# Squares of x on ScalarE, a halo split in two pieces, first units read in halves, and a new order of the first phase

## What was changed

- The squares of x move from GpSimd to ScalarE, after its roundings of x; VectorE still adds them up. GpSimd has no work left in the first phase besides constants.
- The halo was scaled and rounded in eight pieces of 126 columns on ScalarE, and its rest taken in eight on VectorE. Now VectorE scales half of it at a time into `halo32`, ScalarE rounds that half, VectorE subtracts: two pieces each.
- Units 0, 1 and 2 are read in two transfers of 256 KB, and the first half has a semaphore of its own. The transfers are issued in a new order.
- Two more matmuls on the constant stand ahead of the third tile of unit 0 (`FILL`).
- The first steps of ScalarE and VectorE are now part of the sorted list, and the list `MOVED`, which orders the whole first phase, has new entries.

```diff
--- before.py
+++ after.py
@@ -71,6 +71,7 @@
 
 WARM_UPS = 9
 WARM_AGAIN = 5
+FILL = {2: 2}
 
 
 def unit_columns(u):
@@ -121,32 +122,40 @@
 
 START = (0, 2, 1, 3)
 
-BIAS_AFTER = 1
-
 X_STEP = 2
-START_LOADS = (("w", 0), ("x", 0), ("x", 1), ("w", 1), ("x", 2), ("x", 3), ("halo", 0), ("w", 2))
-START_DATA = ((0, 0), 0, 1, (0, 1), 2, 3, (1, 0), (1, 1), 4, 5, 6, 7, 8, 9, 10, 11, (2, 0), 12, 13, 14, 15, (2, 1))
+START_LOADS = (("half", 0), ("x", 0), ("half", 1), ("x", 1), ("half", 2), ("x", 2), ("half", 3), ("x", 3),
+               ("halo", 0), ("half", 4), ("half", 5))
+
+START_HI = (("half_hi", 0), ("x_hi", 0), ("x_hi", 1), ("copy_rows", 0), ("half_hi", 1), ("x_hi", 2), ("x_hi", 3),
+            ("half_hi", 2), ("half_hi", 3), ("x_hi", 4), ("x_hi", 5), ("x_hi", 6), ("x_hi", 7), ("square_x", 0),
+            ("square_x", 1), ("halo_hi", 0), ("half_hi", 4), ("halo_hi", 1), ("half_hi", 5), ("square_x", 2),
+            ("square_x", 3), ("square_halo", 0))
+
+START_REST = (("half_rest", 0), ("x_rest", 0), ("x_rest", 1), ("copy_halo_bias", 0), ("half_rest", 1), ("x_rest", 2),
+              ("x_rest", 3), ("half_rest", 2), ("half_rest", 3), ("x_rest", 4), ("x_rest", 5), ("x_rest", 6),
+              ("x_rest", 7), ("halo_scale", 0), ("halo_scale", 1), ("halo_rest", 0), ("half_rest", 4),
+              ("halo_rest", 1), ("half_rest", 5), ("make_gains", 0))
 
 
 MOVED = {
...
 }
 
 
@@ -157,6 +166,8 @@
               for u in range(HALVED, U_OUT + SLOTS)]
     steps += [(EARLY_REST[u] if u in EARLY_REST else 2 * u - LATE_REST[u >= 14], "weight_rest", u)
               for u in range(HALVED, U_OUT + SLOTS - 1)]
+    for start in (START_HI, START_REST):
+        steps += [(place * 0.1 - 10, name, n) for place, (name, n) in enumerate(start)]
     steps += [(time, name, 0) for time, name in OTHER_STEPS]
     steps += [(time, "evacuate", s) for s, time in EVACUATED.items()]
     for n, (squared, summed) in enumerate(HEAD_STEPS):
@@ -243,6 +254,7 @@
         x_gains = sb("x_gains", [P, KD + KD * TX])
         x_own = x_gains[:, KD:KD + KD * TC].rearrange("p (k t) -> p k t", k=KD)
         x_halo = x_gains[:, KD + KD * TC:].rearrange("p (k t) -> p k t", k=KD)
+        halo32 = sb("halo32", [P, KD, HX])
         h = sb("h", [P, KD, T])
         u_hi = sb("u_hi", [P, KD, TX], F32R)
         u_lo = sb("u_lo", [P, KD, TX], F32R)
...
@@ -416,6 +430,9 @@
         def half_columns(half):
             return slice(half * HALF, (half + 1) * HALF)
 
+        def half_tiles(half):
+            return slice(half * KD // 2, (half + 1) * KD // 2)
+
         def logits_of(a):
 
             if ATTENTION[a] is None:
@@ -456,8 +473,10 @@
                 sp.dma_start(out[:, d * OWN:(d + 1) * OWN], h[:, d, FFN_HALO:T]).then_inc(out_stored, 16)
 
             for kind, n in START_LOADS:
-                if kind == "w":
-                    load(n)
+                if kind == "half":
+                    u, half = divmod(n, 2)
+                    sp.dma_start(w_raw[:, u, half_columns(half)], w_main[u][:, half_columns(half)]) \
+                      .then_inc(w_loaded[u] if half else w_half_loaded[u], 16)
                 elif kind == "x":
                     part = slice(KD + n * X_STEP * TC if n else 0, KD + (n + 1) * X_STEP * TC)
                     sp.dma_start(x_gains[:, part], x[:, part]).then_inc(x_loaded[n], 16)
@@ -497,13 +516,6 @@
             pool.memset(halo_table, 0.0).then_inc(table_zeroed, 1)
             pool.memset(mean_branch[:, :], 1.0 / CONV_WIDTH)
             pool.memset(mean_eps[:, :], EPS / D_MODEL).then_inc(consts_set, 1)
-            for n in range(KD // X_STEP):
-                pool.wait_ge(x_loaded[n], 16)
-                tiles = slice(n * X_STEP, (n + 1) * X_STEP)
-                pool.tensor_tensor(x_square[:, tiles, HX:], x_own[:, tiles, :], x_own[:, tiles, :], ALU.mult) \
-                    .then_inc(x_squared, 1)
-            pool.wait_ge(halo_loaded, 16)
-            pool.tensor_tensor(x_square[:, :, 0:HX], x_halo, x_halo, ALU.mult).then_inc(x_squared, 1)
             for u in range(UNITS):
                 if not rest_on_vector(u):
                     weight_rest(pool, u, rest_by_pool, POOL_STEP)
@@ -516,6 +528,10 @@
                 pe.matmul(o, hi, a_hi, start=first, stop=False)
                 pe.matmul(o, hi, a_lo, start=False, stop=False)
                 return pe.matmul(o, lo, a_hi, start=False, stop=last)
+
+            def keep_warm(times):
+                for _ in range(times):
+                    pe.matmul(psum[:, STAT_BANK, 0:P], mean_model[:, :], mean_model[:, :], start=True, stop=True)
 
             def weight(u, k):
                 return [w[:, u % SLOTS, k * P:(k + 1) * P] for w in (w_hi, w_lo)]
@@ -549,9 +565,11 @@
                     pe.wait_ge(*rest_done(s))
                 for k in range(half * KD // 2, (half + 1) * KD // 2):
                     if s == 0:
+                        if half == 0 and k in FILL:
+                            keep_warm(FILL[k])
                         pe.wait_ge(x_split, k + 1)
                     if s == T_K:
-                        pe.wait_ge(halo_split, k + 1)
+                        pe.wait_ge(halo_split, 1 + k // (KD // 2))
                     mm = passes(o, *weight(s, k), u_hi[:, k, o0:], u_lo[:, k, o0:], k == 0, k == KD - 1)
                 if half == 1:
                     mm.then_inc(unit_done, 1)
@@ -695,8 +713,7 @@
                     mm.then_inc(unit_done, 1)
 
             pe.wait_ge(mean_set, 1)
-            for _ in range(WARM_UPS):
-                pe.matmul(psum[:, STAT_BANK, 0:P], mean_model[:, :], mean_model[:, :], start=True, stop=True)
+            keep_warm(WARM_UPS)
             for name, n in FIRST_PHASE:
                 if name == "project":
                     project(n // 2, n % 2)
@@ -706,8 +723,7 @@
                     statistic(ST_MIX, mean_model[:, :], square_sum[:, :], TX)
                 elif name == "bias":
                     make_bias()
-                    for _ in range(WARM_AGAIN):
-                        pe.matmul(psum[:, STAT_BANK, 0:P], mean_model[:, :], mean_model[:, :], start=True, stop=True)
+                    keep_warm(WARM_AGAIN)
                 elif name == "head_stat":
                     if n == 0:
                         pe.wait_ge(fixed_loaded, 16)
@@ -747,7 +763,7 @@
                 act.activation(w_hi[:, u % SLOTS, 0:n], w_raw[:, u % RAW_SLOTS, 0:n], ACT.Copy).then_inc(w_hi_done, 1)
 
             def half_hi(u, half):
-                act.wait_ge(w_loaded[u], 16)
+                act.wait_ge(w_loaded[u] if half else w_half_loaded[u], 16)
                 part = half_columns(half)
                 act.activation(w_hi[:, u, part], w_raw[:, u, part], ACT.Copy) \
                    .then_inc((first_half_hi_done, w_hi_done)[half], 1)
@@ -760,15 +776,19 @@
                 act.activation(into, into, ACT.Exp, scale=-0.5).then_inc(rstd_ready, 1)
 
             def x_hi(k):
-                if k >= KD:
-                    act.wait_ge(halo_loaded, 16)
-                    k -= KD
-                    act.activation(u_hi[:, k, 0:HX], x_halo[:, k, :], ACT.Copy, scale=x_gains[:, k:k + 1]) \
-                       .then_inc(halo_hi_done, 1)
-                    return
                 act.wait_ge(x_loaded[k // X_STEP], 16)
                 act.activation(u_hi[:, k, HX:], x_own[:, k, :], ACT.Copy, scale=x_gains[:, k:k + 1]) \
                    .then_inc(x_hi_done, 1)
+
+            def halo_hi(half):
+                act.wait_ge(halo_scaled, half + 1)
+                act.activation(u_hi[:, half_tiles(half), 0:HX], halo32[:, half_tiles(half), :], ACT.Copy) \
+                   .then_inc(halo_hi_done, 1)
+
+            def square_x(n):
+                tiles = slice(n * X_STEP, (n + 1) * X_STEP)
+                act.wait_ge(x_loaded[n], 16)
+                act.activation(x_square[:, tiles, HX:], x_own[:, tiles, :], ACT.Square).then_inc(x_squared, 1)
 
             def square_head(n):
                 act.wait_ge(head_scaled, n + 1)
@@ -870,19 +890,25 @@
 
             act.dma_start(table_buckets, bias_consts).then_inc(table_loaded, 16)
             act.preload_act_table_set(LN_EXP_SET)
-            for data in START_DATA:
-                if isinstance(data, tuple):
-                    half_hi(*data)
-                    continue
-                x_hi(data)
-                if data == BIAS_AFTER:
-                    act.wait_ge(rows_done, 1)
-                    act.activation(rows, psum[0:N_HEADS, PT_BANKS[0], 0:REL], ACT.Copy).then_inc(rows_copied, 1)
-            act.wait_ge(eps_set, 1)
             for name, n in FIRST_PHASE:
                 if name == "weight_hi":
                     weight_hi(n)
+                elif name == "half_hi":
+                    half_hi(n // 2, n % 2)
+                elif name == "x_hi":
+                    x_hi(n)
+                elif name == "halo_hi":
+                    halo_hi(n)
+                elif name == "copy_rows":
```

(92 more changed lines are left out.)

## The computation

```python
def rms_norm(x, g):
    return x * lax.rsqrt(jnp.mean(x * x, axis=-1, keepdims=True) + EPS) * g

u = rms_norm(h, norm_mix_g)
proj = jnp.einsum('bsd,de->bse', u, w_in)          # 1024 -> 2304
y_conv = gate_b * causal_dwconv(gate_c * hc, conv_w)       # parts of proj
y_attn = sliding_window_attention(q, k, v, sinks, bias, d)  # window 128
y = concatenate([rms_norm(y_conv, ...), rms_norm(y_attn, ...)])
h = h + jnp.einsum('bse,ed->bsd', y, w_out)
u = rms_norm(h, norm_ffn_g)
up = causal_dwconv(jnp.einsum('bsd,df->bsf', u, w_up), ffn_conv_w) + ffn_conv_b
h = h + jnp.einsum('bsf,fd->bsd', silu(up[..., :D_FF]) * up[..., D_FF:], w_down)
```

## The kernel as it stood

| | us |
|---|---|
| median of 3 runs (308.51 to 308.71) | 308.59 |
| the profiled execution's own time | 309.71 |
| its span on the slowest core | 307.7 |
| PE busy (98% of the span) | 300.9 |
| DVE busy (79%) | 241.8 |
| ACT busy (58%) | 177.4 |
| POOL busy (24%) | 73.9 |

### Profiler output for the unedited kernel

How to read it: one execution, slowest core, us unless ns; L and a number is a source line. 1 busy time by engine, 2 the same in 40 slices (tenths; PEclk the granted TensorE clock), 3 DMA queues, 4 the chain that set the end, 5 groups by cost and what they waited for, 6 DMA issues and landing times.

```text
span 307.7 us, 5985 instructions; the slowest of 8 cores (304.6 to 307.7 us)
## 1 busy us (share of the span) xinstructions
PE 300.9 (98%) x2383; PEld 290.8 (95%) x2383; DVE 241.8 (79%) x443; ACT 177.4 (58%) x319; POOL 73.9 (24%) x53
## 2 busy tenths in 40 slices
PE   8889999999999999999999999999999999999996
PEld 6789989879999999999999999999999999999996
DVE  1896797898997985999999999999999984444410
ACT  2872875858566764866765765765665643333310
POOL 1700000000000000655645746646644000000000
DMA  6956762243653654466565556555655669776400
GB/s 173 287 198 203 229 185 68 70 136 125 210 179 105 201 206 144 136 207 193 178 207 163 180 182 198 186 178 187 192 172 168 173 165 257 217 210 204 130 19 17
DMA packets 16839, 52.61 MB, mean 171 GB/s; under 512 B 1795, under 2 KB 4140, under 8 KB 16812
## 3 DMA queue, kind: packets, MB, share of 16 engines
q1 hardware_dynamic: 16768, 52.18, 54.8%
q10 hardware_dynamic: 44, 0.05, 0.1%
HBM read 51.16 MB, written 1.06 MB: 170 GB/s over the span
## 4 chain that ended last, share of the span: by engine, by line
PE 88%; DVE 7%; DMA 2%; issue 1%; ACT 0%; SPq 0%; DVEq 0%
PE psum L516 28%; PE psum L518 27%; PE psum L517 27%; DMA x_gains<-x 2%; DVE w_lo L412 2%; DVE u_lo L988 1%; PE psum L649 1%; PE psum L605 1%; PE psum L531 1%; PE psum L626 1%; DVE w_lo L949 1%; DVE scratch L1033 1%; DVE scratch L1043 1%; DVE g_lo L1047 0%; DVE scratch L1025 0%
## 5 line engine op out<-in xcount | busy, mean ns | idle before, releaser
L516 PE MATMUL psum<-u_hi,w_hi 128*128 128x258 f32 (+2 forms) x496 | 145.7, 294 | 2.3 <-DVE w_lo L949 1.3
L518 PE MATMUL psum<-u_hi,w_lo 128*128 128x258 f32 (+2 forms) x496 | 142.1, 287 | 0.0
L517 PE MATMUL psum<-u_lo,w_hi 128*128 128x258 f32 (+2 forms) x496 | 141.7, 286 | 0.0
L747 ACT ACTIVATE w_hi<-w_raw 128x1024 fp32r<-128x1024 f32 (+1 forms) x91 | 93.6, 1034 | 35.6 <-PE psum L518 30.5
L412 POOL TENSOR_TENSOR w_lo<-w_raw,w_hi 128x512 fp32r<-128x512 f32 x40 | 66.1, 1672 | 152.4 <-ACT w_hi L747 152.4
L412 DVE TENSOR_TENSOR w_lo<-w_raw,w_hi 128x1024 fp32r<-128x1024 f32 (+1 forms) x71 | 85.0, 1204 | 21.0 <-ACT w_hi L747 20.9
L516 PEld LDWEIGHTS psum<-u_hi,w_hi 128*128 128x128 f32 x496 | 94.6, 191 | 5.5 <-DVE w_lo L949 1.6
L517 PEld LDWEIGHTS psum<-u_lo,w_hi 128*128 128x128 f32 x496 | 95.2, 192 | 0.4
L518 PEld LDWEIGHTS psum<-u_hi,w_lo 128*128 128x128 f32 x496 | 94.8, 191 | 0.0
L516 PE MATMUL psum<-g_hi,w_hi 128*128 128x256 f32 (+1 forms) x240 | 67.4, 281 | 0.0
L518 PE MATMUL psum<-g_hi,w_lo 128*128 128x256 f32 (+1 forms) x240 | 67.2, 280 | 0.0
(11 more groups left out here) (125 smaller groups left out, 211.9 us busy)
## 6 DMA issues: line engine op xcount, KB each, us to landing
w_raw<-w_main SPq DMA_DIRECT2D x70, 512.0 KB, 4.3
w_raw<-w_down SPq DMA_DIRECT2D x16, 448.0 KB, 4.4
w_raw<-w_down SPq DMA_DIRECT2D x8, 512.0 KB, 4.3
bias<-bias_rows SPq DMA_DIRECT2D x2, 512.0 KB, 6.4
out<-h SPq DMA_DIRECT2D x8, 128.0 KB, 4.3
x_gains<-x SPq DMA_DIRECT2D x3, 260.0 KB, 8.9
x_gains<-x SPq DMA_DIRECT2D x1, 504.0 KB, 10.1
x_gains<-x SPq DMA_DIRECT2D x1, 264.0 KB, 7.1
```

The source lines that it names most:

```text
L516: pe.matmul(o, hi, a_hi, start=first, stop=False)
L517: pe.matmul(o, hi, a_lo, start=False, stop=False)
L518: return pe.matmul(o, lo, a_hi, start=False, stop=last)
L747: act.activation(w_hi[:, u % SLOTS, 0:n], w_raw[:, u % RAW_SLOTS, 0:n], ACT.Copy).then_inc(w_hi_done, 1)
```

## Expected

It took PE as the bound, almost only matmuls from 16.57 us on, with early waits for VectorE; 3.9 us gained in units 0 and 1, half a microsecond off for new waits: 308.6 - 3.3 = 305.3 us, range 303.8 to 307.3.

## Measured

Run time stayed within half a per cent, down by 0.29%.

The changed kernel takes 307.53 us (307.50 to 307.96, 7 runs) where the kernel before takes 308.51 us beside it (308.34 to 308.71, 7 runs). The ratio is 0.9971, with a 95% interval of 0.9959 to 0.9982: 0.3% faster, 1.0 us. The forecast was 305.3 us.

A forecast was written before the change was run, and what follows sets the result against it.

The forecast's parts named there:

- VectorE is held up early by GpSimd's squares: First u_lo and w_lo pieces: GpSimd squaring beside VectorE makes it late, some 4.4 us of VectorE time on the path.
- Units 0 and 1 end 3.9 us earlier: First 48 matmuls: end of unit 1 at 18.6 us in place of 22.5.
- The first matmul stays near 10.7 us: Start of unit 0: no earlier start, as PE is then still busy with bias and warm-ups.
- The first 12 matmuls stay 0.215 us apart: Units 0 and 1: 12 matmuls at 0.215 us (2.6 us), fills 1.0 us, then 36 at 0.12 us (4.3 us).
- Half a microsecond is taken off for new waits: After units 0 and 1: possible waits for unit 3, the squares' sum and dense VectorE work up to 92 us.
- The gain then arrives whole: From 16.57 us on, almost only matmuls, PE busy 98% of the span: early gain arrives whole unless VectorE or transfer waits.
- The way to the other side: Between 23 and 92 us: a VectorE or ScalarE step delays PE, fills add 1 us: 309.4 us; chance of slower 0.05.
- If the faster spacing came 1.5 us later: Units 0 and 1: variant with the 0.12 us spacing starting later, for a gain of 2.5 us in place of 3.9.
- 3.9 less 0.5: Whole kernel: early gain less the half microsecond for new waits, entered as 3.3 us off 308.6.
- 308.6 + 1.0: Whole kernel, slower outcome: early gain waited away and 1 us of fills added, given as 309.4 us.

## Afterwards

### Why the time fell by less than was forecast

The main cause is a cost that the forecast did not have. The change adds a tile, `halo32`, and it moved TensorE's streamed tiles by 4032 bytes. From then on the matmuls of the feed-forward part were issued a little further apart on the mean (0.8 ns in the up projections, 1.7 ns in the down projections), with no wait and at a granted clock of 1.00: 838 matmul records in 100 us before, 832 after. The feed-forward part took 1.7 us longer (122.59 + 61.76 = 184.35 us before and 123.40 + 62.64 = 186.04 after, the same on all eight cores within 0.05 us). With `halo32` behind all other tiles, and nothing else changed, the two stretches were 122.6 and 61.8 us again and the kernel took 306.06 us; with 64 unused bytes behind it, 305.49 us; and the kernel from before the change with an unused tile of 4032 bytes in that place took 310.93 us against 308.72 us beside it. Of the 2.2 us by which the forecast was too low 1.7 are this cost; most of the rest is an early gain read from one core.

Point by point:

- *VectorE is held up early by GpSimd's squares, and taking them away frees some 4 us of its work.* Right. The eight u_lo pieces of 260 columns took 5.4 to 7.8 us on the cores before and 3.6 on all of them after. With the squares put back on GpSimd the kernel took 310.04 us in place of 307.53. The Trainium skill (SBUF — State Buffer, section "Who interferes with whom") says that a VectorE instruction with two SBUF inputs contends with a GpSimd instruction that reads SBUF. The trace agrees: two such pieces took 3.29 us beside GpSimd's squares and 0.88 us without them.
- *Units 0 and 1 end 3.9 us earlier, at 18.6 us.* The mechanism was right, the size was read from the wrong core. The forecast summed the timeline of the slowest core, which started unit 2 at 22.5 us, while the mean of the eight cores was 20.2. After the change the mean is 17.3: 2.9 us. On that core alone it was 5.8 us (22.5 to 16.7), but it was then no longer the slowest. By the means over the cores the 2.9 us are 0.9 from an earlier first matmul, 0.6 from shorter waits, and 1.4 from matmuls that follow each other faster.
- *The first matmul stays near 10.7 us.* Wrong on most cores: it started between 7.5 and 8.4 us on seven of them after the change, and from 8.05 to 10.69 us before. How long the bias and the warm-ups take depends on TensorE's spacing at that time: 2.50 us for ten passes on core 1 before, 1.38 us on core 3 after.
- *The first 12 matmuls stay 0.215 us apart and the other 36 come 0.12 us apart, at a granted clock of 1.00 throughout.* Read from one core, and it did not hold on the others. Before the change 0 to 27 of the first 48 matmuls, by core, had the spacing of 0.215 us, 16 on the mean; after it none had on seven cores and seven had on one. 258 columns in 0.215 us are 1.2 columns in a ns, the lower of the clock's two levels, 1.2 GHz; in 0.12 us they are 2.15, which is above that level and so the level of 2.4 GHz. On five cores the profile shows the fall as a granted clock of 0.50 to 0.52, each time after TensorE had waited for VectorE; on core 1, which the forecast read, it shows 1.00 at either spacing. So the shorter pieces on VectorE seem to have paid twice: TensorE waited less, and its clock stayed up. With the squares back on GpSimd the eight cores had 64 matmuls at the spacing of 0.215 us, the changed kernel 7, and its two forms with the tiles at the old offsets 19 and 21; chance has a part in it that these runs don't separate. The clock shows in the other executions too: the mean granted clock was below 0.998 on 65 of 120 cores in 15 runs of the kernel before, and on none of 56 in seven runs of the changed one.
- *Half a microsecond is taken off for new waits.* About right. TensorE now waits 0.7 to 1.6 us for unit 2's rest on most cores and up to 1.4 us for the first roots, and yet the gain was 2.9 us at unit 2 and 2.6 us at 118 us. The wait for unit 2 goes back to the transfer of the halo, which lands at 14.42 us on core 3.
- *The gain then arrives whole, unless VectorE or a transfer becomes the wait.* This step failed. TensorE was busy without a gap, and so the forecast took the feed-forward part as fixed at 184 us and put no price on the new tile. That part grew by 1.7 us. A busy engine's time per instruction can change with the place of its data. With the early gain as the mean over the cores at 118 us, the sum is 308.5 - 2.6 + 1.7 = 307.6 us; 307.53 was measured.
- *The way to the other side was a step of the new order ahead of one that TensorE needs.* It did not come: up to the feed-forward statistic nothing of the gain but 0.3 us was lost, in longer waits.

Three of the forecast's sums are slightly off by its own numbers, and none of them decides the outcome. If the faster spacing came 1.5 us later, that would be seven matmuls and 0.7 us, so 3.2 us less and not 2.5. 3.9 less 0.5 is 3.4 and not 3.3. And 308.6 + 1.0 is 309.6 and not 309.4.

The half reads, the new order and the fills together bring little. The changed kernel with the squares on GpSimd again and the kernel before with the unused 4032 bytes have the same two late stretches, 123.4 and 62.6 us. The first took 310.04 us and the second 310.93, but their cores ended at 307.40 and 307.31 us on the mean over all runs. So what is left of the change gives nothing on the mean of the cores and 0.9 us in the medians of the slowest core. Nearly all of the gain is the squares' move. The single shares of the half reads, the order and the fills were not tried.

### What to carry to other kernels

When a change adds or resizes a tile, compare the spacing of matmuls in a stage that the change does not touch, by counting the matmuls in one long stretch of each trace; if it moved, put the new tile behind the others or fill it up so that the old offsets return. Read an early gain from all cores and not from the slowest one, since the slowest core of one execution is an outlier; the mean granted clock of each core tells on which ones TensorE's clock fell. And a helper's work on GpSimd that reads SBUF is paid by VectorE: on a chain that runs through VectorE, ScalarE is the better place for it if it has time.

### What the runs showed of the hardware

- The place of tiles in SBUF sets the spacing of matmuls in float32r: with all tiles behind the weights moved by 4032 bytes, the 528 down matmuls took 62.64 us in place of 61.76 (1.7 ns each, by division), the 122.6 us before them 123.4. Moved by 4096 bytes they took 61.76 us. The effect was the same on all eight cores, in every kernel profiled, to within 0.05 us. It is not the same for all matmuls: the 27.8 us between the statistic of the convolution and that of the feed-forward part grew by less than 0.1 us. What in the chip does it was not found.
- The down matmuls have a fixed rhythm, which changes with the place. On core 0 their starts lie 113, 116, 118 and 120 ns apart, give or take one, over and over before the change and with 4096 bytes more. After it the pattern repeats only every eight: 123, 117, 117, 122, 115, 116, 120, 117 ns.
- TensorE's spacing early in the kernel differs from core to core in one execution. Before the change the cores had between none and 27 of the first 48 matmuls of 258 columns at the spacing of 0.215 us; after it, none on seven cores and seven on one. On five cores the granted clock was 0.50 to 0.52 in these stretches, after waits of TensorE (1.36 us was the last on core 5); on cores 1 and 3 before, and on core 5 after, the profile showed 1.00.
- Beside GpSimd's squares VectorE's pieces of 260 columns took up to 2.1 us each, and 0.45 without.
